# Gate projections on two column strips of TensorE, decode value projections on four

## The chip, the cores and the metric

One core of a Trainium2 chip runs the whole step as one program. The metric is the device time of one launch in microseconds (us), the median over runs of the same program. The hardware profiler recorded one further execution; rows below come from it, and their times count from the start of its span.

## What is computed

One inference step of a two-layer decoder for 256 prompt tokens and 32 decode tokens (8 sequences of 4), model width 1024, everything in fp32. Layer 0 is an mLSTM followed by a dense SwiGLU, layer 1 latent attention over a paged cache followed by a top-2-of-8 mixture of experts. The change touches only the projections at the head of layer 0:

```python
xn = rms_norm(x, g_norm)
proj = xn @ w_in                      # 1024 -> q 512, k 512, v 1024, o 1024, gates 16
q, k, v, o, gates = jnp.split(proj, [hq, 2 * hq, 2 * hq + hv, 2 * hq + 2 * hv], axis=-1)
gates = gates.astype(jnp.float32) + b_gate.astype(jnp.float32)
gates = GATE_CAP * jnp.tanh(gates / GATE_CAP)
logi = gates[..., :A_HEADS]           # 8 input gates
logf = jax.nn.log_sigmoid(gates[..., A_HEADS:])   # 8 forget gates
```

The chunkwise recurrence, the head norm, the output projection and all of layer 1 follow and are the same in both kernels.

## The kernel before

The five engines run five instruction streams, written out by hand in `build`, and meet only through semaphores; nothing plans the order. The normalised input `xn` is kept transposed: 8 chunks of 128 features on the partitions, 288 tokens along the free axis (`TOK` cuts them into two prompt tiles of 128 and one decode tile of 32). A product over 1024 features is eight matmuls that accumulate in one PSUM bank (`product`, lines 446 to 449). The trace shows two MATMUL records and two weight loads for each fp32 matmul.

TensorE's stream at the head of layer 0: the keys (`k0`, lines 479 to 488); the two gate products (491 and 492), each with 8 columns of `wg` as the stationary operand and 288 tokens moving, one into bank 4 and the next into bank 5; the queries (`q0`, 493 to 498); then for each half `n` of the value columns (513 to 522) a product for each token tile, with `xn` stationary (128, 128 and 32 columns) and 512 weight columns moving. After the first half `state_rows` (499 to 511) transposes gate rows that VectorE has made out of the gates. After the second half the keys are transposed to token order (525 to 529) and the loop over heads begins (594 to 611).

`out_d` and `done_d` hand bank 2 and bank 3 in turn to VectorE, which copies each value tile to `VX` (`take_values`, 1094 to 1098) and gives the bank back with `gd_free`. `out_a` and `done_a` do the same with banks 0 and 1 for ScalarE, which takes the query tiles (1566 to 1568). ScalarE turns the gate products into `rU` and `rE` (1560 to 1565), and after `state_rows` makes the exponentials of lines 1571 to 1578. Banks 6 and 7 aren't used between the first sum of squares (461) and the first `attend` (555). `oT`, at 5400 in the arena, is first written by `gate_copy` (1584), in the loop over heads.

SyncE's queue loads the weight chunks in the order k0, q0, v0, v1, o0, o1, out0, out1 and on into the feed-forward weights (1886 to 1911). Seven slots of 2 MB hold them, and the load of a chunk into a used slot waits until the last product with the old one has counted up (`release`). The constants come in one transfer (1873) ahead of the gains, which TensorE's first instruction waits for. GpSimd's queue waits for `gates_full` before it overwrites `wg` with the router weights (1789 and 1790).

Of the kernel before, what the change touches and what calls it, by code (L numbers as in the profile page):

```python
# [27 lines left out]
P = 128  # L28
D = 1024
DC = D // P  # L30
TP = 256
NB, NS = 8, 4
TS = NB * NS
T = TP + TS
TOK = [(0, P, 0), (P, P, 1), (TP, TS, 2)]
H = 8
HP = H // 2
DK, DV = 64, 128
CAP = 15.0
NOPE, ROPE = 128, 64  # L40
# [13 lines left out]
CW = 512  # L54
# [21 lines left out]
for _name, _rows in GAINS:  # L76
# [2 lines left out]


CONSTS = [("ident", P), ("ones", P), ("pmask", P), ("smask", (NB // 4) * TS), ("cos", T), ("sin", T),
          ("rot", ROPE), ("bsel", NB), ("eps", 1), ("one", 1)]
GB = 4
GROUPS = NB // GB
CG = 6
# [15 lines left out]
def build(nc, i, out):  # L101
    ALU = mybir.AluOpType
    ACT = mybir.ActivationFunctionType
    AX = mybir.AxisListType

    with ExitStack() as ctx:
# [17 lines left out]
        xn = sb("xn", [P, DC, T])  # L124
        cs = sb("cs", [P, CCOLS])
        gT = sb("gT", [P, GROWS])
        wg = sb("wg", [P, DC, 2 * H])
        cols = sb("cols", [P, 16])
        tiny = sb("tiny", [H, 32])
# [10 lines left out]
        bank = [ctx.enter_context(nc.psum_tensor(f"bank{n}", [P, 512], F32)) for n in range(5)]  # L140
# [14 lines left out]
        def area(at, *dims, rows=P):  # L155
            n = 1
            for d in dims:
                n *= d
            v = arena[0:rows, at:at + n]
            if len(dims) == 2:  # L160
                return v.rearrange("p (a b) -> p a b", a=dims[0])
            if len(dims) == 3:
                return v.rearrange("p (a b d) -> p a b d", a=dims[0], b=dims[1])
            return v
# [5 lines left out]
        qT, kT = area(3096, HP, T), area(4248, HP, T)  # L170
        Cp = area(17832, HP, DV + 1)
        oT = area(5400, DC, T)
        Ke = area(7704, 3, H * DK)
        Ce = area(9240, HP, NB, DV + 1)
        ac = area(13368, ACOLS)
# [2 lines left out]
        rU, rE, rA, rM, rZ = (area(14296 + T * k, T, rows=H) for k in range(5))  # L178
# [71 lines left out]
        def table(*dims):  # L250
# [16 lines left out]
        names = """ld_const ld_x ld_gain ld_tiny ld_wg ld_state ld_ac ld_pages ld_wr ld_gf  # L267
            gt_full gt_ready bg_ready x_full x_ready sq_ready ss_full std_ready xn_ready
            ga_full ga_free gd_full gd_free gates_full lf_ready rows_ready uT_full uT_ready e_ready
            qe_ready s_full D_made exp_done W_made nd_full hd_free kd_made og_full og_free sig_ready  # L270
            st_full st_free dn_ready hstd_ready hn_ready yt_full y_ready stored
            ckv_raw ckv_ready kr_ready cq_raw cq_ready ss2_full std2_ready sq2_ready
            uk_ready qn_ready rr_ready qr_ready rot_full ql_ready
# [6 lines left out]
        S = {n: sem(n) for n in names}  # L280
# [137 lines left out]
        def _(pe):  # L418
# [22 lines left out]
            def done_d(ins, last_of=None):  # L441
                ins.then_inc(S["gd_full"], 1)
                if last_of:
                    release[CH[last_of]] = (S["gd_full"], n_gd[0])

            def product(o, pairs):
                for n, (w, x) in enumerate(pairs):
                    ins = pe.matmul(o, w, x, start=(n == 0), stop=(n == len(pairs) - 1))  # L448
                return ins
# [19 lines left out]
            for m in range(DC):  # L469
                if m >= 2:  # L470
                    pe.wait_ge(S["x_ready"], m - 1)
                for t0, tn, tt in TOK:
                    ins = pe.transpose(bank[m % 2][:, t0:t0 + tn], xtok[0:tn, tt, m * P:(m + 1) * P],
                                       ident[0:tn, 0:tn])
# [6 lines left out]
            w = wview("k0", DC, CW)  # L481
            for m in range(HP):
                o = out_d()
                for k in range(DC):
                    if m == 0:
                        pe.wait_ge(S["xn_ready"], k + 1)
                    ins = pe.matmul(o[:, 0:T], w[:, k, m * P:(m + 1) * P], xn[:, k, :], start=(k == 0), stop=(k == DC - 1))  # L487
                done_d(ins, "k0" if m == HP - 1 else None)
            pe.wait_ge(S["ld_wg"], 16)
            pe.wait_ge(S["gt_ready"], 1)  # L490
            product(bank[4][0:H, 0:T], [(wg[:, k, 0:H], xn[:, k, :]) for k in range(DC)])
            product(bank[5][0:H, 0:T], [(wg[:, k, H:2 * H], xn[:, k, :]) for k in range(DC)]).then_inc(S["gates_full"], 1)
            arrived("q0")
            w = wview("q0", DC, CW)
            for m in range(HP):
                o = out_a()
                ins = product(o[:, 0:T], [(w[:, k, m * P:(m + 1) * P], xn[:, k, :]) for k in range(DC)])
# [15 lines left out]
            for n in range(2):  # L513
                name = f"v{n}"
                arrived(name)
                w = wview(name, DC, CW)
                for t0, tn, tt in TOK:
                    o = out_d()
                    ins = product(o[0:tn, :], [(xn[:, k, t0:t0 + tn], w[:, k, :]) for k in range(DC)])
                    done_d(ins, name if tt == 2 else None)  # L520
                if n == 0:
                    state_rows()


            for t0, tn, tt in TOK:
                o = out_d()
                for j in range(HP):
                    ins = pe.transpose(o[0:tn, j * P:(j + 1) * P], kT[:, j, t0:t0 + tn], ident)
# [83 lines left out]
            for h in range(H):  # L612
# [5 lines left out]
                o = bank[4 + h % 4]  # L618
# [4 lines left out]
            for m in range(DC):  # L623
                name = f"out{m // 4}"
                arrived(name)
                w = wview(name, DC, CW)
                o = out_d()
                for k in range(DC):
                    if m == 0:
                        pe.wait_ge(S["y_ready"], k + 1)  # L630
                    ins = pe.matmul(o[:, 0:T], w[:, k, (m % 4) * P:(m % 4 + 1) * P], oT[:, k, :], start=(k == 0), stop=(k == DC - 1))  # L631
# [4 lines left out]
            for h in range(FGU):  # L636
                pe.wait_ge(S["f_lo"], h + 1)
                w = [fview(wpart[:, h % STAGES, part, :], h) for part in range(2)]
                for q in range((FHALF[h][2] + P - 1) // P):
                    f = 2 * (h // 2) + q  # L640
                    rows = P if f < FT - 1 else FLAST
                    o = out_a() if h % 2 == 0 else out_d()
                    for k in range(DC):
                        if f == 0 and h == 0:
                            pe.wait_ge(S["xp_lo"], k + 1)
                        ins = split_product(o[0:rows, 0:T], [p[:, k, q * P:q * P + rows] for p in w],
                                            [xp[:, part, k, :] for part in range(2)], k == 0, k == DC - 1)
# [877 lines left out]
        def _(a):  # L1525
# [8 lines left out]
            def link(ins):  # L1534
                n_link[0] += 1
                ins.then_inc(S["achain"], 1)
                a.wait_ge(S["achain"], n_link[0])
# [22 lines left out]
            a.wait_ge(S["gates_full"], 1)  # L1560
            a.wait_ge(S["bg_ready"], 1)
            a.activation(rU, bank[4][0:H, 0:T], ACT.Tanh, bias=tiny[:, 2:3], scale=1.0 / CAP)
            link(a.activation(rE, bank[5][0:H, 0:T], ACT.Tanh, bias=tiny[:, 3:4], scale=1.0 / CAP))
            link(a.activation(rE, rE, ACT.Exp, scale=-CAP))
            a.activation(rE, rE, ACT.Ln, bias=c("one", H), scale=1.0).then_inc(S["lf_ready"], 1)
            for m in range(HP):
                o = in_a()
                a.activation(qT[:, m, :], o[:, 0:T], ACT.Copy, scale=DK ** -0.5).then_inc(S["ga_free"], 1)
            a.wait_ge(S["uT_full"], 1)
            a.wait_ge(S["dn_ready"], 1)  # L1570
            a.activation(eI.rearrange("p a b -> p (a b)"), bank[5][:, 0:HP * TS], ACT.Exp)
# [4 lines left out]
            a.activation(uT[0:TS, 2, H:2 * H], bank[4][0:TS, 48 + H:48 + 2 * H], ACT.Exp)  # L1576
            a.activation(emT[:, 0:16].rearrange("p (a b) -> p a b", a=2), rows3[:, :, 2 * H:3 * H], ACT.Exp)
            a.activation(emT[0:2 * TS, 16:20], bank[4][0:2 * TS, 80:80 + HP], ACT.Exp).then_inc(S["e_ready"], 1)

            def decay_exp(h):  # L1580
                a.wait_ge(S["D_made"], h + 1)
# [398 lines left out]
def shape_constants():  # L1980

    import numpy as np

    f = np.float32
    r = np.arange(P)
    t = np.arange(TS)
    parts = {
        "ident": np.eye(P), "ones": np.ones((P, P)), "rot": np.zeros((P, ROPE)), "bsel": np.zeros((P, NB)),
        "eps": np.full((P, 1), EPS), "one": np.ones((P, 1)),
        "pmask": np.where(r[None, :] <= r[:, None], 0.0, NEG),  # L1990
    }
    parts["smask"] = np.concatenate(
        [np.where((t[None, :] // NS == GB * g + r[:, None] // TS) & (t[None, :] % NS <= r[:, None] % NS), 0.0, NEG)
         for g in range(GROUPS)], axis=1)
    half = ROPE // 2
    parts["rot"][half + np.arange(half), np.arange(half)] = -1.0
    parts["rot"][np.arange(half), half + np.arange(half)] = 1.0
    parts["bsel"][t, t // NS] = 1.0
    pos = np.concatenate([np.arange(TP), PAST + t % NS]).astype(f)
    inv = (f(10000.0) ** (-np.arange(half, dtype=f) / f(half))).astype(f)  # L2000
    ang = (pos[:, None] * inv[None, :]).astype(f)
    for name, fn in (("cos", np.cos), ("sin", np.sin)):
        tab = fn(ang).astype(f).T
        parts[name] = np.concatenate([tab, tab, np.zeros((P - ROPE, T))])
    const = np.concatenate([parts[n] for n, _ in CONSTS], axis=1).astype(f)
    m = {
        "tri": np.where(r[:, None] <= r[None, :], 1.0, 0.0), "iota": np.tile(r, (P, 1)),
        "eidx": np.tile(np.arange(2 * E) // 2, (P, 1)), "kbase": np.tile(P * (1 + np.arange(2 * E) % 2), (P, 1)),
        "jidx": np.tile(np.repeat(np.arange(EXTRA), 2 * E), (P, 1)), "ebase": np.tile(P * np.arange(E), (P, 1)),
        "xbase": np.tile(P * (E - 1 - np.arange(E)), (P, 1)), "tok": np.stack([r, r + P, r + TP], axis=1),  # L2010
        "valid": np.stack([np.ones(P), np.ones(P), r < TS], axis=1),
    }
    mconst = np.concatenate([m[n] for n, _ in MCONSTS], axis=1).astype(f)
    tri = np.where(r[:, None] <= r[None, :], 0.0, NEG)
    own = np.full((P, TS), NEG)
    own[:TS] = np.where((t[:, None] // NS == t[None, :] // NS) & (t[:, None] <= t[None, :]), 0.0, NEG)
    selp = np.zeros((P, HP, P))
    for j in range(HP):
        selp[2 * j, j, :DK] = 1.0
        selp[2 * j + 1, j, DK:] = 1.0  # L2020
    aconst = np.concatenate([tri, np.zeros((P, P)), tri, own, selp.reshape(P, -1)], axis=1).astype(f)
    return {"const": const, "mconst": mconst, "aconst": aconst}
# [25 lines left out]
```

## Time and profile before

| | us |
|---|---|
| median of 3 runs | 1770.68 |
| lowest and highest run | 1770.49, 1771.25 |
| span of the profiled execution | 1772.1 |
| TensorE busy in it | 1647.0 |

Of the profiled execution the page gives the span and no other time. Busy time is summed over the whole span, in which the mixture of experts has the largest part; the head of layer 0, which the change touches, lies between about 20 and 125 us. So what a change there is worth is read from the stretch itself: from the chain of waits in order of time, and from the starts of successive instructions. A MATMUL record lasts longer than the step to the next one, since matmuls overlap in the array: what one costs is the step.

### The profile page before, as it was taken

Reading aid. Unit: us, or ns where it says so; the run is one execution under the profiler, and the core shown is the slowest. Engines: PE = TensorE matmul, PEld = TensorE weight load, DVE = VectorE, ACT = ScalarE, POOL = GpSimd, SP = SyncE. Lnnn points to the kernel's source line nnn. Section 1 sums busy time; section 2 is a strip of 40 time slices with the busy share of each in tenths; the row PEclk is TensorE's granted clock in tenths of the full one; section 3 lists DMA queues with packets and bytes.
Section 4 is the critical chain, followed back from the end, with each engine's and each line's share of the span. In section 5 each row is a group of like instructions: output and inputs, shape, how many; then the busy total and the mean of one; then the engine's idle time right before and its main releaser. Section 6 shows DMA issues by size and latency. Waiting matters only on the chain.

```text
span 1772.1 us, 23063 instructions
## 1 busy us (share of the span) xinstructions
PE 1647.0 (93%) x8284; PEld 1323.1 (75%) x8284; DVE 1151.1 (65%) x1157; ACT 924.6 (52%) x847; POOL 101.9 (6%) x146
## 2 busy tenths in 40 slices
PE   5999899999889989689999999999999999999993
PEld 3647679999755757568788788788787887887882
DVE  2223444544434632468888888888888888888886
ACT  1102324433201422057777777777777777777774
POOL 2001100001021100000000000000000000000001
PEclk9999799999989998789999999999999999999997
DMA  9803524346721134259999999999999999999993
GB/s 256 319 0 66 85 95 143 131 129 159 222 82 38 42 130 166 80 207 385 368 358 382 337 391 377 340 384 380 347 387 375 350 384 334 393 378 339 393 377 107
DMA packets 218910, 452.49 MB, mean 255 GB/s; under 512 B 11045, under 2 KB 45418, under 8 KB 218858
## 3 DMA queue, kind: packets, MB, share of 16 engines
q1 hardware_dynamic: 209034, 428.96, 67.5%
q0 software_dynamic: 8544, 22.26, 4.8%
q10 hardware_dynamic: 1280, 0.54, 0.2%
q8 instruction: 36, 0.59, 0.1%
q14 instruction: 16, 0.13, 0.0%
HBM read 440.33 MB, written 11.40 MB: 255 GB/s over the span
## 4 chain that ended last, share of the span: by engine, by line
PE 84%; DVE 6%; ACT 5%; issue 2%; DMA 2%; SPq 0%; POOL 0%; ACTq 0%; POOLq 0%; DVEq 0%
PE bank L452 17%; PE bank L454 16%; PE bank L453 16%; PE bank L448 10%; ACT wpart L1748 3%; PE wide L454 3%; PE wide L452 3%; PE wide L453 3%; DVE wpart L1016 2%; PE bank L631 2%; PE bank L888 2%; PE bank L769 1%; PE wide L968 1%; PE wide L461 1%; PE bank L487 1%
## 5 line engine op out<-in xcount | busy, mean ns | idle before, releaser
L1016 DVE TENSOR_TENSOR wpart<-mring,wpart 128x2048 fp32r<-128x2048 f32 x339 | 775.2, 2289 | 138.3 <-ACT wpart L1748 138.3
L1748 ACT ACTIVATE wpart<-mring 128x2048 fp32r<-128x2048 f32 x336 | 642.8, 1918 | 195.2 <-PE bank L454 101.2
L452 PE MATMUL bank<-wpart,xgp 128*128 128x512 f32 x896 | 357.1, 399 | 7.1 <-DVE wpart L1016 5.6
L454 PE MATMUL bank<-wpart,xgp 128*128 128x512 f32 x896 | 350.5, 391 | 0.0
L453 PE MATMUL bank<-wpart,xgp 128*128 128x512 f32 x896 | 350.0, 391 | 0.0
L452 PEld LDWEIGHTS bank<-wpart,xgp 128*128 128x128 f32 x896 | 168.8, 188 | 46.9 <-DVE wpart L1016 11.6
L454 PEld LDWEIGHTS bank<-wpart,xgp 128*128 128x128 f32 x896 | 168.7, 188 | 36.4
L453 PEld LDWEIGHTS bank<-wpart,xgp 128*128 128x128 f32 x896 | 169.1, 189 | 33.1
L452 PE MATMUL bank<-ffparts,wpart 128*128 128x288 f32 (+1 forms) x528 | 159.2, 301 | 4.8 <-DVE ffparts L1016 4.2
L453 PE MATMUL bank<-ffparts,wpart 128*128 128x288 f32 (+1 forms) x528 | 156.3, 296 | 0.0
L454 PE MATMUL bank<-ffparts,wpart 128*128 128x288 f32 (+1 forms) x528 | 155.8, 295 | 0.0
L1016 DVE TENSOR_TENSOR wpart<-ring,wpart 128x2048 fp32r<-128x2048 f32 (+4 forms) x46 | 75.8, 1663 | 85.2 <-ACT wpart L1545 85.2
L452 PEld LDWEIGHTS bank<-ffparts,wpart 128*128 128x128 f32 (+1 forms) x528 | 98.5, 186 | 8.6 <-issue 6.9
L452 PE MATMUL bank<-wpart,hhp 128*128 128x512 f32 x224 | 89.0, 398 | 11.4 <-DVE hhp L1016 11.4
L454 PEld LDWEIGHTS bank<-ffparts,wpart 128*128 128x128 f32 (+1 forms) x528 | 99.1, 188 | 0.0
L453 PEld LDWEIGHTS bank<-ffparts,wpart 128*128 128x128 f32 (+1 forms) x528 | 98.9, 187 | 0.0
L1545 ACT ACTIVATE wpart<-ring 128x2048 fp32r<-128x2048 f32 (+4 forms) x46 | 63.7, 1403 | 50.3 <-PE bank L454 27.6
L454 PE MATMUL bank<-wpart,hhp 128*128 128x512 f32 x224 | 87.4, 390 | 0.0
L453 PE MATMUL bank<-wpart,hhp 128*128 128x512 f32 x224 | 87.3, 390 | 0.0
L454 PE MATMUL wide<-wpart,hhp 128*128 128x512 f32 x224 | 87.3, 390 | 0.0
L452 PE MATMUL wide<-wpart,hhp 128*128 128x512 f32 x224 | 87.3, 390 | 0.0
L453 PE MATMUL wide<-wpart,hhp 128*128 128x512 f32 x224 | 87.2, 389 | 0.0
(367 smaller groups left out, 1852.4 us busy)
## 6 DMA issues: line engine op xcount, KB each, us to landing
mring<-in_w_gate_m SPq DMA_DIRECT2D x114, 1024.0 KB, 6.1
mring<-in_w_up_m SPq DMA_DIRECT2D x113, 1024.0 KB, 6.4
mring<-in_w_down_m SPq DMA_DIRECT2D x112, 1024.0 KB, 6.2
ring<-in_w_in_a SPq DMA_DIRECT2D x6, 2048.0 KB, 24.4
ring<-in_w_down_d SPq DMA_DIRECT2D x8, 1344.0 KB, 7.0
ring<-in_w_gate_d SPq DMA_DIRECT2D x5, 2048.0 KB, 8.0
ring<-in_w_up_d SPq DMA_DIRECT2D x5, 2048.0 KB, 8.0
ring<-in_cache_ckv SPq DMA_DIRECT2D x40, 128.0 KB, 2.1
```

The costliest lines, as they stand in the source:

```text
L448: ins = pe.matmul(o, w, x, start=(n == 0), stop=(n == len(pairs) - 1))
L452: pe.matmul(o, a[0], b[0], start=start, stop=False)
L453: pe.matmul(o, a[1], b[0], start=False, stop=False)
L454: return pe.matmul(o, a[0], b[1], start=False, stop=stop)
L461: ins = pe.matmul(bank[7][:, 0:T], ones, sq[:, m, :], start=(m == 0), stop=(m == chunks_ - 1))
L487: ins = pe.matmul(o[:, 0:T], w[:, k, m * P:(m + 1) * P], xn[:, k, :], start=(k == 0), stop=(k == DC - 1))
L631: ins = pe.matmul(o[:, 0:T], w[:, k, (m % 4) * P:(m % 4 + 1) * P], oT[:, k, :], start=(k == 0), stop=(k == DC - 1))
L769: ins = pe.transpose(bank[n % 2][0:rows, pg * P:(pg + 1) * P], src, ident)
L888: ins = pe.matmul(o[:, 0:T], w[:, k, (m % 4) * P:(m % 4 + 1) * P], xn[:, k, :], start=(k == 0), stop=(k == DC - 1))
L1016: return v.tensor_tensor(dst, src, high.bitcast(F32), ALU.subtract)
L1545: return a.activation(dst, src, ACT.Copy)
L1748: a.activation(wpart[:, stage(h), 0, :], mring[:, place(h % IH), :], ACT.Copy).then_inc(S["hi_ready"], 1)
```

## The change

The two gate products are interleaved, chunk by chunk, and their outputs lie in the same bank at partitions 0 to 7 and 32 to 39, that is on two column strips of the array. For the 32 decode tokens of each half of the value columns, the eight matmuls go to four strips, two on each, into bank 6 (first half) or 7 (second), ahead of the prompt tiles. The four partial sums lie on four groups of 32 partitions. ScalarE copies them to `vparts` (in the space of `oT`), and one matmul with the new constant `fold` (four stacked 32 by 32 identities) adds them up, after the prompt tiles and a wait for that copy. VectorE takes the result as it took the decode tile before. The constants grow from 1098 to 1130 columns.

```diff
-CONSTS = [..., ("rot", ROPE), ("bsel", NB), ("eps", 1), ("one", 1)]
+CONSTS = [..., ("rot", ROPE), ("bsel", NB), ("fold", TS), ("eps", 1), ("one", 1)]
...
+        vparts = [area(5400 + CW * n, CW) for n in range(2)]
...
-            product(bank[4][0:H, 0:T], [(wg[:, k, 0:H], xn[:, k, :]) for k in range(DC)])
-            product(bank[5][0:H, 0:T], [(wg[:, k, H:2 * H], xn[:, k, :]) for k in range(DC)]).then_inc(S["gates_full"], 1)
+            for k in range(DC):
+                pe.matmul(bank[4][0:H, 0:T], wg[:, k, 0:H], xn[:, k, :], start=(k == 0), stop=(k == DC - 1))
+                ins = pe.matmul(bank[4][32:32 + H, 0:T], wg[:, k, H:2 * H], xn[:, k, :], start=(k == 0), stop=(k == DC - 1))
+            ins.then_inc(S["gates_full"], 1)
...
-                for t0, tn, tt in TOK:
+                for k0 in range(0, DC, 4):
+                    for q in range(4):
+                        ins = pe.matmul(bank[6 + n][q * TS:(q + 1) * TS, :], xn[:, k0 + q, TP:T], w[:, k0 + q, :],
+                                        start=(k0 == 0), stop=(k0 == DC - 4))
+                ins.then_inc(S["vs_full"], 1)
+                for t0, tn, tt in TOK[0:2]:
                     o = out_d()
-                    ins = product(o[0:tn, :], [(xn[:, k, t0:t0 + tn], w[:, k, :]) for k in range(DC)])
-                    done_d(ins, name if tt == 2 else None)
+                    ins = product(o[:, :], [(xn[:, k, t0:t0 + tn], w[:, k, :]) for k in range(DC)])
+                    done_d(ins, name if tt == 1 else None)
+                pe.wait_ge(S["vp_ready"], n + 1)
+                o = out_d()
+                done_d(pe.matmul(o[0:TS, :], c("fold"), vparts[n], start=True, stop=True))
                 if n == 0:
                     state_rows()
...
-            link(a.activation(rE, bank[5][0:H, 0:T], ACT.Tanh, bias=tiny[:, 3:4], scale=1.0 / CAP))
+            link(a.activation(rE, bank[4][32:32 + H, 0:T], ACT.Tanh, bias=tiny[:, 3:4], scale=1.0 / CAP))
...
                 a.activation(qT[:, m, :], o[:, 0:T], ACT.Copy, scale=DK ** -0.5).then_inc(S["ga_free"], 1)
+            a.wait_ge(S["vs_full"], 1)
+            a.activation(vparts[0], bank[6][:, :], ACT.Copy).then_inc(S["vp_ready"], 1)
             a.wait_ge(S["uT_full"], 1)
...
             a.activation(emT[0:2 * TS, 16:20], bank[4][0:2 * TS, 80:80 + HP], ACT.Exp).then_inc(S["e_ready"], 1)
+            a.wait_ge(S["vs_full"], 2)
+            a.activation(vparts[1], bank[7][:, :], ACT.Copy).then_inc(S["vp_ready"], 1)
...
+    parts["fold"] = np.tile(np.eye(TS), (P // TS, 1))
```

## Rows read from the trace of the kernel before

**Rows 1.** The page: span and the chain that ended last, by engine.
```profile
span 1772.1 us, 23063 instructions
...
PE 84%; DVE 6%; ACT 5%; issue 2%; DMA 2%; SPq 0%; POOL 0%; ACTq 0%; POOLq 0%; DVEq 0%
```

**Rows 2.** Windows: stretch, its us, then busy us of PE, PEld, DVE, ACT, POOL; clock, DMA.
```profile
60.00:80.00 20.00, 20.00 (x75) 14.25 (x76) 7.03 (x31) 6.06 (x10) 3.06 (x5) 1.00 0.96 348
80.00:100.00 20.00, 20.00 (x70) 8.61 (x69) 4.17 (x6) 0.64 (x6) 0.00 (x0) 1.00 0.15 56
100.00:120.00 20.00, 20.00 (x49) 7.24 (x48) 2.03 (x5) 0.08 (x2) 0.00 (x0) 1.00 0.00 0
```

**Rows 3.** The chain that ended last, in order of time: start us, us, what.
```profile
52.14 3.98 PE bank L448 x16
56.12 3.88 PE wide L448 x16
60.00 36.43 PE bank L448 x112
...
98.98 20.93 PE bank L448 x48
...
124.67 5.64 PE bank L448 x16
...
132.60 4.08 PE bank L448 x16
```

**Rows 4.** VectorE's timeline: the copies of the second half's value tiles out of PSUM.
```profile
106.08 0.69 DVE L1097 COPY arena<-bank 128x512 f32<-128x512 f32 x1 [5.38 <-PE bank L448]
112.94 0.69 DVE L1097 COPY arena<-bank 128x512 f32<-128x512 f32 x1 [6.17 <-PE bank L448]
119.93 0.68 DVE L1097 COPY arena<-bank 32x512 f32<-32x512 f32 x1 [6.29 <-PE bank L448]
```

**Rows 5.** TensorE's timeline around 621 us: cached-key scores, four outputs of 32 partitions in turn.
```profile
621.22 3.64 PE L816 MATMUL wide<-ring,arena 128*32 128x512 f32 x32
624.68 0.31 PE L816 MATMUL wide<-arena 128*32 128x32 f32 x16
```

**Rows 6.** TensorE's timeline: the first state products, two outputs of 64 partitions, and what follows.
```profile
131.93 0.67 PE L582 MATMUL bank<-arena 128*64 128x129 f32 x8
132.53 0.75 PE L448 MATMUL bank<-xn,ring 128*128 128x288 f32 x2
```

**Rows 7.** TensorE's timeline: changes of form, gates to queries, and decode values to state rows.
```profile
58.86 1.13 PE L448 MATMUL wide<-xn,wg 128*8 128x288 f32 x4
59.92 1.00 PE L448 MATMUL bank<-xn,ring 128*128 128x288 f32 x3
...
94.55 1.88 PE L448 MATMUL bank<-ring,xn 128*32 128x512 f32 x4
96.36 0.58 PE L504 MATMUL bank<-cs,arena 8*128 8x8 f32 x8
```

**Rows 8.** ScalarE: a copy of a full PSUM bank (line 1693); its timeline around the state rows.
```profile
L1693 ACT ACTIVATE ring<-bank x24: 586/592/598, 578.8 to 649.9; 128x512 f32<-128x512 f32 x24
...
75.75 0.41 ACT L1568 ACTIVATE arena<-bank 128x288 f32<-128x288 f32 x1 [3.47 <-PE bank L448]
...
99.92 0.15 ACT L1578 ACTIVATE arena<-bank 64x4 f32<-64x4 f32 x1
```

**Rows 9.** SyncE's weight loads up to 130 us: line 1911; DMA issues of that stretch.
```profile
L1911 SPq DMA_DIRECT2D ring<-in_w_in_a x6: 422/5556/17813, 6.2 to 40.0; - x6
...
DMA to landing us min/median/max: 7.7/24.2/32.9
...
cs<-in_const SPq DMA_DIRECT2D x1, 549.0 KB, 11.4
```

**Rows 10.** Windows: two stretches at the lower clock (columns as in rows 2).
```profile
124.40:127.80 3.40, 3.40 (x10) 2.48 (x10) 2.58 (x6) 0.55 (x1) 0.00 (x0) 0.50 0.00 0
199.50:220.00 20.50, 16.31 (x68) 10.09 (x64) 9.83 (x23) 7.57 (x11) 5.46 (x8) 0.50 0.71 120
```

More of the change, by code:

```diff
@@ L81 @@
 CONSTS = [("ident", P), ("ones", P), ("pmask", P), ("smask", (NB // 4) * TS), ("cos", T), ("sin", T),
-          ("rot", ROPE), ("bsel", NB), ("eps", 1), ("one", 1)]
+          ("rot", ROPE), ("bsel", NB), ("fold", TS), ("eps", 1), ("one", 1)]
 GB = 4
@@ L269, in build @@
             ga_full ga_free gd_full gd_free gates_full lf_ready rows_ready uT_full uT_ready e_ready
-            qe_ready s_full D_made exp_done W_made nd_full hd_free kd_made og_full og_free sig_ready
+            qe_ready vs_full vp_ready s_full D_made exp_done W_made nd_full hd_free kd_made og_full og_free sig_ready
             st_full st_free dn_ready hstd_ready hn_ready yt_full y_ready stored
```

## The prediction

> **What bounds the kernel now.** I read the page first, for the engine that carries the end: 84% of the chain that ended last is TensorE's own time [rows 1]. That says which engine matters, not what this stretch is worth, so the windows come next: from 60 to 120 us TensorE is busy in all 60 us, at the full granted clock (1.00, the 2.4 GHz level), and the DMA engines, nearly full until 80 us, then fall idle [rows 2]. The chain in order of time closes the matter: in this stretch it goes from TensorE work to TensorE work, first gate product, second gate product, then 112 records of queries and first values, later 48 of the second values [rows 3]. No step of it waits for another engine until VectorE copies the last value tile at 119.93 us [rows 4]. So each step taken from TensorE here brings everything behind it forward, and the question is how many steps go.
>
> The price of a step is the distance between starts, not a record's length. A gate product is 16 records in 3.88 us, 0.243 us each [rows 3]. A value tile of 128 prompt tokens is the distance of two copies, 112.94 - 106.08 = 6.86 us, 16 records of 0.429 us. The decode tile behind it takes 119.93 - 112.94 = 6.99 us, though it fills 32 of 128 columns: as many steps, and 0.13 us more [rows 4].
>
> **Do strips run side by side?** The kernel already has the pattern. The cached-key scores give each group of four fp32 matmuls (32 stationary columns, 512 moving, 128 rows) four outputs 32 partitions apart, in one bank. Their 32 records take 624.68 - 621.22 = 3.46 us to the start of the next form; one after another, at 0.429, they would need 13.7 us [rows 5]. So one step of four costs 0.43 us, the price of one record. For two strips the nearest rows are the first state products: 8 records from 131.93 to 132.53 us, 0.60 us with both edges, where 129 columns at the gates' rate (0.243 x 129/288 = 0.109) would need 0.87 us in a row [rows 6]. Four steps of two are 0.44, which leaves 0.16 for the edges.
>
> **The edges.** Going from one form to another costs a little. Into the 32-column form: the 0.13 us above. Out of it: from 94.55 four records of 0.429 would end at 96.27, and the next form starts at 96.36, 0.09 us later. When what follows has 128 columns, its first record is also slow: three query records last 1.00 us, where two steps and one record length (0.49 + 0.40) make 0.89; so 0.09 + 0.11 = 0.20 us [rows 7].
>
> **The sum.** Gates: 32 records in 32 steps become 32 records in 16 steps of two; the edges at both ends stay. 16 x 0.243 = 3.88 us less.
>
> Values, for each half: the decode tile's 16 steps, 6.86 us, go. Its eight matmuls on four strips are 4 steps of four, 1.73 us (half of 3.46). The fold is one matmul with 512 columns moving, two steps, 0.86 us. The short form is now entered and left twice, so one entry and one exit to 128 columns are new: 0.13 + 0.20 = 0.33 us. Together 6.86 - 1.73 - 0.86 - 0.33 = 3.94 us less, and 7.88 us for both halves.
>
> The constants grow by 32 columns, 16 KB on 549. TensorE's first instruction waits for the gains queued behind them. If all of the 11.4 us to landing [rows 9] were bytes, that would be 0.34 us; if the queue hides it, nothing. I take 0.1 us, nearer to nothing, because most of that time passes before this transfer's turn.
>
> In all 3.88 + 7.88 - 0.1 = 11.7 us less. Against the profiled execution that is a span of 1760.4 after 1772.1. The median of the runs, 1770.68, is 1.4 us under that span, and I carry the difference over to it: 1759.0 us.
>
> **Edits costed at nothing, and their cover.** The two copies on ScalarE: a full bank takes 0.59 us there [rows 8]. The first stands behind the last query copy; it waits about 1.9 us into the value half and would be done by 2.5, while TensorE works on two prompt tiles, 13.7 us, before it waits for it. Queued behind that copy is only the wait for the state rows, some 14 us later. The second stands behind the exponentials that end at 99.92 us, 1 us after the second half starts at 98.98 [rows 3, 8], so it isn't late either, and the next work on ScalarE is in the loop over heads. Were that cover gone, each copy would cost its 0.59 us plus a semaphore turn.
>
> VectorE takes as many tiles as before. The copy of the second prompt tile (0.69 us) used to lie beside a 6.99 us decode tile; now it lies beside the fold, 0.13 + 0.86 us, and still fits before the fold's own copy, so the pause of TensorE at the key transposes stays as it is.
>
> Loads: the value weights are wanted 4 us earlier and the first output-gate weights about 12 us earlier, near 113 instead of 124.67. The last of the six loads of this matrix is issued at 40.0 us, and no load takes over 32.9 us to land: 72.9 us at the latest [rows 3, 9]. The queue's later loads wait for slots that TensorE frees and move with it; a value slot is even released one tile earlier. GpSimd's router load and the zero fills behind `gates_full` come 3.9 us earlier, into the same full DMA queue; what they delay are weights with some 40 us in hand.
>
> Nothing behind the stretch is tied to a time of its own: feed-forward weights, cache pages and expert weights are all requested on counts of finished work. So I expect the 11.7 us to reach the end.
>
> **A rule that speaks against it.** The scores' steady step gives the full factor of four [rows 5], but a burst here is only four steps long. The Trainium skill (TensorE: Matmul & The Clock Gate, Part 3, measured speedup) gives less for packing: 3 column tiles of 32 columns 2.38 times, 4 row tiles 3.07. Read as the price of each burst, that makes the decode part 6.86/3.07 = 2.23 us by an estimate from that page, 1.0 us less gain for both halves: 1760.0 instead of 1759.0. By the rows it is 1.73, and I stay with that: TensorE takes the tail of a burst into the next edge, which is priced above.
>
> **The rivals.**
>
> *Tails are paid in full.* Each burst ends with its last record's length beyond the step: for gates 0.40 - 0.24 = 0.16 us, and for values about the same. If nothing overlaps it, and the interleaved gates also lose an edge of 0.11 to 0.20, each of the three bursts costs up to 0.36 us more, 1.1 us in all: 1760.1 us; with twice that, 1761.2. The rule of the Trainium skill above would land there. For it: short bursts. Against: the priced edges already hold most of a tail [rows 7]. Chance 0.09.
>
> *The clock.* TensorE drops to 0.50, the 1.2 GHz level, for 3.4 us at the first gate tile of the heads, and for 20.5 us around the end of the mLSTM, where it is busy for 16.31 of 20.50 us [rows 10]. One short stretch on dense work costs 5.64 - 4.08 = 1.56 us: the first gate tile against a later one [rows 3]. The work just ahead of these stretches gets shorter, so they can shift or grow; two more give 1759.0 + 3.1 = 1762.1, one fewer 1757.4. For it: the stretch behind the change already has such drops. Against: the three runs differ by 0.8 us only. Chance 0.06.
>
> *A wait in place of the work.* If the fold waits for a late copy, or a load isn't there, gates' gain or one half's goes: about 1763. Rows 8 and 9 speak against it. Chance 0.03.
>
> *Strips run in turn*, so the change doesn't do what it says: the other side. The interleaving then buys nothing, and each change of strip costs an exit's 0.09 us [rows 7]. Gates: 16 changes, +1.4 us. Values: 16 steps as before, eight changes, fold and new edges, 0.7 + 0.86 + 0.33 = +1.9 us for each half. Together 5.2 us more: 1775.9. It decides from the point where a step of four costs over 6.86 - 0.86 - 0.33 = 5.67 / 4 = 1.42 us instead of 0.43, with no gain on the gates. Rows 5 and 6 speak plainly against it. Chance 0.03.
>
> **How the numbers follow.** My forecast, 1759.0, has the remaining 0.79. The range goes from 1756.5 (one low stretch fewer, 1.56, and edges at half their price, about 0.7) to 1762.5 (the first two rivals at their far ends). About 0.2%, 3.5 us, is what a measurement of this kernel can tell from no change. All cases but the last end over 3.5 us below, 0.97 of the chance; I move 0.03 of it to no change, for worse ends of the second and third. Faster 0.94, same 0.03, slower 0.03.
>
> **What would show it.** In the changed kernel's trace, the gates should start at about 52.1 and hand over to the queries near 56.0. The strips of a value half should show 16 records in 1.73 us, a step of four every 0.43; then two prompt tiles of 6.86; then a fold of two records without idle time for ScalarE ahead of it. The state rows should start near 88.5 instead of 96.36 [rows 7], and the first gate tile of the heads near 113 instead of 124.67 [rows 3]. Steps of 0.86 or 1.7 us, or TensorE idle ahead of the fold, would prove me wrong, as would the same lead at the heads and less of it at the end.

## The result, and the profile after

The change made the kernel slower: 1777.01 us, the median of 6 runs (1775.32 to 1780.85), after 1770.59 (6 runs, 1769.79 to 1771.96). The ratio is 1.0037, with a 95% interval of 1.0026 to 1.0048. The forecast was 1759.0. The profiled execution spans 1774.5 us after 1772.1 [rows 1]. (A run's time lies some 2 us above the span of the same execution, 1776.46 for 1774.5 here, so the execution profiled before was a long one, about 1774 by this estimate, where its median is 1770.59. That is why the spans differ by 2.4 us and the medians by 6.4.)

The head of layer 0 did what the prediction said. This is its chain in order of time (start us, us, what); lines 493 and 494 are the gate products, 522 the strips of the decode values, 531 the folds, 1108 VectorE's copies of the value tiles:

```profile
34.85 15.76 PE bank L488 x64
50.60 0.34 PE bank L493
...
54.59 15.72 PE bank L449 x64
70.31 1.85 PE wide L522 x16
72.16 13.93 PE bank L449 x32
86.09 0.97 PE bank L531 x2
...
89.61 1.85 PE wide L522 x16
91.47 13.93 PE bank L449 x32
105.40 0.99 PE bank L531 x2
106.41 0.69 DVE arena L1108
...
111.09 5.77 PE bank L449 x16
```

Its timeline shows the two strips of the gates, a step of two every 0.24 us from 50.53 to 54.18, and the queries right behind:

```profile
50.53 0.41 PE L493 MATMUL bank<-xn,wg 128*8 128x288 f32 x1
50.54 0.41 PE L494 MATMUL bank<-xn,wg 128*8 128x288 f32 x1
50.78 0.41 PE L493 MATMUL bank<-xn,wg 128*8 128x288 f32 x1
50.79 0.41 PE L494 MATMUL bank<-xn,wg 128*8 128x288 f32 x1
...
54.18 0.41 PE L494 MATMUL bank<-xn,wg 128*8 128x288 f32 x1
54.52 15.79 PE L449 MATMUL bank<-xn,ring 128*128 128x288 f32 x64
```

From the first gate record to the first gate tile of the heads it is now 111.09 - 50.60 = 60.5 us in the chain, where it was 124.67 - 52.14 = 72.5 [rows 3]. That is 12.0 us less; the sum had said 11.8 for this stretch. (The gates also start 1.5 us earlier. The 64 key records ahead of them take 15.76 us here, at a granted clock of 1.00, and took 17.45 in the execution before, where the granted clock was 0.64 from 34.69 to 38.00 us. Of the change only the larger transfer of constants lies ahead of them, and in the experiments below the gates start anywhere from 50.6 to 54.2 us, the latest with no instruction changed, so I don't count that difference as its doing.)

So the time was lost later. Which stretch grew? The grouped rows of the page, before and then after, show it (line, engine, operation, names, shapes, count, then busy us and mean ns of one; TensorE's lines 452 to 454 have become 453 to 455):

```profile
L452 PE MATMUL bank<-wpart,xgp 128*128 128x512 f32 x896 | 357.1, 399 | 7.1 <-DVE wpart L1016 5.6
L454 PE MATMUL bank<-wpart,xgp 128*128 128x512 f32 x896 | 350.5, 391 | 0.0
...
L453 PE MATMUL bank<-ffparts,wpart 128*128 128x288 f32 (+1 forms) x528 | 156.3, 296 | 0.0
```
```profile
L453 PE MATMUL bank<-wpart,xgp 128*128 128x512 f32 x896 | 360.3, 402 | 6.7 <-DVE wpart L1027 5.2
L455 PE MATMUL bank<-wpart,xgp 128*128 128x512 f32 x896 | 355.0, 396 | 0.0
...
L454 PE MATMUL bank<-ffparts,wpart 128*128 128x288 f32 (+1 forms) x528 | 156.3, 296 | 0.0
```

The matmuls of the feed-forward (`ffparts`) are what they were. Each matmul record of the experts is 3 to 5 ns longer, 402 after 399 and 396 after 391, though no line of the diff touches an expert. (An expert product is three matmuls over the high and low parts of its two operands, `split_product`; the three lines are those.) Their first and last starts say what that comes to. The rows for the tile `xgp` from 740 us on, before and after (duration min/median/max in ns, then first and last start in us; the count at the end is of a sample), for the third of the three split matmuls:

```profile
L454 PE MATMUL bank<-wpart,xgp x896: 388/389/628, 762.4 to 1728.9; 128*128 128x512 f32 x180
```
```profile
L455 PE MATMUL bank<-wpart,xgp x896: 390/397/632, 745.8 to 1731.4; 128*128 128x512 f32 x180
```

The experts start 16.6 us earlier and take 985.6 us from first to last where they took 966.5: 19.1 us more. (Of the 16.6, 12.0 are the head and 1.5 the keys; the other 3 come behind the head, in work that the diff doesn't change.) TensorE's timeline in the middle of a run of them shows the step, before and after:

```profile
1023.89 0.39 PE L452 MATMUL bank<-wpart,xgp 128*128 128x512 f32 x1
1024.12 0.39 PE L453 MATMUL bank<-wpart,xgp 128*128 128x512 f32 x1
1024.34 0.39 PE L454 MATMUL bank<-wpart,xgp 128*128 128x512 f32 x1
1024.57 0.39 PE L452 MATMUL bank<-wpart,xgp 128*128 128x512 f32 x1
...
1025.25 0.39 PE L452 MATMUL bank<-wpart,xgp 128*128 128x512 f32 x1
```
```profile
1017.04 0.39 PE L453 MATMUL bank<-wpart,xgp 128*128 128x512 f32 x1
1017.27 0.40 PE L454 MATMUL bank<-wpart,xgp 128*128 128x512 f32 x1
1017.51 0.39 PE L455 MATMUL bank<-wpart,xgp 128*128 128x512 f32 x1
1017.74 0.40 PE L453 MATMUL bank<-wpart,xgp 128*128 128x512 f32 x1
...
1018.44 0.39 PE L453 MATMUL bank<-wpart,xgp 128*128 128x512 f32 x1
```

From first to last shown, two rounds of the three lines, six steps, took 1.36 us, 0.227 each; now they take 1.40 us, 0.233 each. No wait has come in (the idle time ahead of these matmuls is 6.7 us after 7.1 in the rows above): it is the same work at a slower step. In the experts the weights are the moving operand (`wpart`), the tokens or the hidden values (`xgp`, `hhp`) the stationary one.

### The profile page after: what moved, and what is told of

It reads as the page before. It is cut to its first block, busy times and chain, and to the rows that moved or that the text cites. A ratio compares the mean times of both kernels' runs of the same rounds, so it can differ in the third digit from the quotient of the medians.

```text
span 1774.5 us, 23073 instructions
## 1 busy us (share of the span) xinstructions
PE 1651.1 (93%) x8288; PEld 1316.6 (74%) x8288; DVE 1151.2 (65%) x1157; ACT 926.2 (52%) x849; POOL 102.4 (6%) x146
## 4 chain that ended last, share of the span: by engine, by line
PE 84%; DVE 6%; ACT 5%; issue 3%; DMA 2%; SPq 0%; POOL 0%; ACTq 0%; POOLq 0%; DVEq 0%
PE bank L453 17%; PE bank L455 17%; PE bank L454 17%; PE bank L449 9%; ACT wpart L1763 3%; PE wide L454 3%; PE wide L455 3%; PE wide L453 3%; DVE wpart L1027 2%; PE bank L899 2%; PE bank L642 2%; PE bank L780 1%; PE wide L979 1%; PE wide L462 1%; PE bank L488 1%
## 5 line engine op out<-in xcount | busy, mean ns | idle before, releaser
L453 PE MATMUL bank<-wpart,xgp 128*128 128x512 f32 x896 | 360.3, 402 | 6.7 <-DVE wpart L1027 5.2
L455 PE MATMUL bank<-wpart,xgp 128*128 128x512 f32 x896 | 355.0, 396 | 0.0
L454 PE MATMUL bank<-wpart,xgp 128*128 128x512 f32 x896 | 354.6, 396 | 0.0
L453 PE MATMUL bank<-wpart,hhp 128*128 128x512 f32 x224 | 90.5, 404 | 10.7 <-DVE hhp L1027 10.7
L455 PE MATMUL bank<-wpart,hhp 128*128 128x512 f32 x224 | 88.9, 397 | 0.0
L454 PE MATMUL bank<-wpart,hhp 128*128 128x512 f32 x224 | 87.9, 393 | 0.0
```

What stands on the lines that cost most here:

```text
L453: pe.matmul(o, a[0], b[0], start=start, stop=False)
L454: pe.matmul(o, a[1], b[0], start=False, stop=False)
L455: return pe.matmul(o, a[0], b[1], start=False, stop=stop)
```

## The experiments

Three causes were possible. **A**: the fold constant made the constants' tensor 128 bytes wider on each partition, so all tensors allocated behind it lie 128 bytes higher; `xgp` and `hhp` are behind it, `wpart` ahead of it. **B**: the new instructions or semaphores, by their place in the program. **C**: the moment at which the expert part starts.

**The shift alone, in the kernel before.**

```diff
         cs = sb("cs", [P, CCOLS])
+        sb("pad", [P, 32])
```

> The kernel before with an unused tensor of 32 columns behind the constants: every tensor behind them lies 128 bytes higher, as in the changed kernel, and not one instruction is new. Theory A (the place in memory of the experts' stationary operands xgp and hhp sets the step of the expert matmuls): the step goes from 227 to about 229 and 238 ns, 4032 steps of about 5 ns more, some 19 us: 1790. Theory B (the new instructions or semaphores, by their place in the program) and theory C (the moment at which the expert part starts): no change, 1770.6, step 227.

1790.26 us after 1772.33, ratio 1.0101 (1.0076 to 1.0126). Not one instruction is new, and 18 us are lost.

```profile
L455 PE MATMUL bank<-wpart,xgp x896: 388/393/628, 762.1 to 1746.6; 128*128 128x512 f32 x180
```

**The change without the shift.** The fold's product reads `foldc` in place of the column block of the constants, and TensorE's first wait counts its transfer too.

```diff
-          ("rot", ROPE), ("bsel", NB), ("fold", TS), ("eps", 1), ("one", 1)]
+          ("rot", ROPE), ("bsel", NB), ("eps", 1), ("one", 1)]
...
         idu = sb("idu", [P, 3, 8], U32)
+        foldc = sb("foldc", [P, TS])
...
+            sp.dma_start(foldc[:, :], i["foldc"]).then_inc(S["ld_gain"], 16)
```

> The changed kernel, but the fold constant is a tensor of its own behind all others, loaded by a transfer of its own of 16 KB, so that no other tensor moves. Theory A: the expert step is 227 ns again, and the gain at the head is left: about 1758 (1777 less 19). Theories B and C: the expert step stays at 229 and 238 ns, and the time near 1777.

1760.64 us after 1772.33, ratio 0.9933 (0.9911 to 0.9956), and the experts' stretch is back at 967.3 us:

```profile
L456 PE MATMUL bank<-wpart,xgp x896: 387/389/628, 748.3 to 1715.6; 128*128 128x512 f32 x180
```

**The semaphores alone.** `vs_full vp_ready` were declared in the kernel before and not used.

> The kernel before with the two new semaphores declared at the same place in the list and never used: all later semaphores have numbers two higher, no tensor and no instruction moves. Theory A and theory C: 1770.6, step 227. The part of theory B that blames the semaphores' numbers: about 1790.

1772.18 us after 1772.33, ratio 0.9997 (0.9986 to 1.0008). With this B and C have fallen. The first run has no new instruction and loses 18 us, the second has nearly all of them and loses nothing; and in the first the experts start at their old time and take the longer step, in the second they start early and take the old one.

**The change with a shift of 256 bytes.**

```diff
         cs = sb("cs", [P, CCOLS])
+        sb("pad", [P, 32])
```

> The changed kernel with 32 more unused columns behind the constants, so that xgp and hhp lie 256 bytes above their place in the kernel before. Theory A, if only the place within 256 bytes counts: step 227 and about 1758. Theory A, if it is something finer or coarser: any other step than with 128 bytes, or the same. Theories B and C: 1777.

1758.33 us after 1772.33, ratio 0.9923 (0.9899 to 0.9948). A shift of 256 bytes costs nothing where 128 cost 18 us, so the place counts within 256 bytes, and one unused tensor of 32 columns turns the changed kernel from slower into faster.

```profile
L456 PE MATMUL bank<-wpart,xgp x896: 387/389/628, 745.6 to 1712.7; 128*128 128x512 f32 x180
```

**Whose place?** Several tensors moved that the experts work on, so the next runs move them apart, in the kernel before. In its allocation `wpart` lies at byte 82048 of each partition and `xgp` at 212352; the distance is 130304, 509 times 256. `hhp` is 8192 behind `xgp`. The first run moves only the stationary operands, by 128 bytes:

```diff
         ybuf = sb("ybuf", [P, D])
+        sb("pad", [P, 32])
```

> The kernel before with 32 unused columns behind ybuf: of all tensors that the experts' matmuls read only xgp and hhp, their stationary operands, lie 128 bytes higher; the constants and the arena keep their places. Theory A1 (the place of the stationary operand itself, within 256 bytes): step 229 and 238 ns, about 1790. Theory A2 (its distance from the moving operand wpart, within 256 bytes): the same, 1790. Theory A3 (another tensor of the arena that VectorE or ScalarE works on): 1771, step 227.

The second moves only `wpart` of the two:

```diff
+        sb("pad", [P, 32])
         wpart = sb("wpart", [P, STAGES, 2, HALFW], F32R)
...
-        sb("below", [P, ARENA - 3 * D - 4 * CW])
+        sb("below", [P, ARENA - 3 * D - 4 * CW - 32])
```

> The kernel before with 32 unused columns ahead of wpart and 32 columns fewer ahead of ybuf: the moving operand wpart lies 128 bytes higher, xgp and hhp stay where they were (the tensors between them move too). Theory A1: step 227 and 1771. Theory A2: step 229 and 238, about 1790. Theory A3: about 1790, since the arena moves.

The third moves both, by leaving out the second half of that diff:

> The kernel before with 32 unused columns ahead of wpart: moving and stationary operands both lie 128 bytes higher, their distance is that of before. Theory A1: about 1790. Theory A2: 1771, step 227. Theory A3: about 1790.

Stationary alone: 1790.07 us, ratio 1.0101 (1.0072 to 1.0131). Moving alone: 1788.47, ratio 1.0092 (1.0063 to 1.0122). Both: 1772.61, ratio 1.0002 (0.9990 to 1.0015), all after 1771.51. In this order:

```profile
L455 PE MATMUL bank<-wpart,xgp x896: 390/394/628, 760.7 to 1746.1; 128*128 128x512 f32 x180
```
```profile
L455 PE MATMUL bank<-wpart,xgp x896: 388/394/628, 758.8 to 1743.8; 128*128 128x512 f32 x180
```
```profile
L455 PE MATMUL bank<-wpart,xgp x896: 387/389/628, 761.1 to 1728.4; 128*128 128x512 f32 x180
```

That settles it for A2, the distance. Either operand alone makes the step slow, both together leave it as it was; in the third run the arena moved too, and nothing came of it. What counts is the distance between the stationary and the moving operand. (The second run moved `xT`, `xn` and the constants along with `wpart`. The runs alone don't tell these four apart, but `wpart` is the only one of them that the slowed matmuls read.)

**Which distances?** The pad behind `ybuf` was made 16, 48 and 8 columns wide.

> The kernel before with 16 unused columns behind ybuf: xgp and hhp lie 64 bytes higher. Theories A1 and A2, if the place counts in blocks of 128 bytes: 1771 and a step of 227 where the 64 bytes don't count, or about 1790 where the operand now reaches into one block more. If it counts more finely: a step between 227 and 233 ns, or another one.

> The kernel before with 48 unused columns behind ybuf: xgp and hhp lie 192 bytes higher. Theory A2 (the distance of stationary and moving operand, within 256 bytes, sets the step): between 227 and 233 ns, most likely 233 as with 64 and 128 bytes, so about 1790. If only some distances cost, 227 and 1771. If another distance is better than a whole 256 bytes, a step under 226.

> The kernel before with 8 unused columns behind ybuf: xgp and hhp lie 32 bytes higher. Theory A2, if every distance but whole 256 bytes costs: 233 ns, about 1790. If 64-byte blocks count: 227 ns and 1771, or as with 64 bytes.

1794.43 us at 64 bytes after 1771.51 (ratio 1.0126, 1.0097 to 1.0155), and one run each, after 1772.49, of 1779.19 at 192 and 1794.33 at 32. The rows, in this order:

```profile
L455 PE MATMUL bank<-wpart,xgp x896: 388/394/632, 761.6 to 1748.2; 128*128 128x512 f32 x180
```
```profile
L455 PE MATMUL bank<-wpart,xgp x896: 388/392/632, 760.6 to 1734.6; 128*128 128x512 f32 x180
```
```profile
L455 PE MATMUL bank<-wpart,xgp x896: 387/396/632, 764.0 to 1750.1; 128*128 128x512 f32 x180
```

First to last start of these matmuls, by how far the distance is from a whole 256 bytes:

| bytes | us | kernels |
|---|---|---|
| 0 | 966.5 to 967.7 | before, two semaphores, both moved, change unshifted, change shifted by 256, and the two runs of the next part |
| 32 | 986.1 | stationary alone |
| 64 | 986.6 | stationary alone |
| 128 | 984.5 to 985.6 | changed kernel, shift alone, stationary alone, moving alone |
| 192 | 974.0 | stationary alone |

No distance tried was better than a whole 256 bytes. My guess for 192, 233 ns and 1790, was wrong: that one costs less than half as much as the others.

**The two parts of the change.** Gates only, with no tensor moved:

> The kernel before with the gate products on two strips and nothing else of the change; no tensor moves. If the sum of the prediction holds: 3.9 us less than before, 16 steps of 0.24 us between the keys and the queries, expert step 227. If the strips ran in turn: no gain, 32 steps.

1768.39 us after 1772.49, ratio 0.9972 (0.9961 to 0.9984): 4.1 us less. From its first gate record at 51.15 the chain comes to the queries at 55.14 us: 4.0 us where there were 7.9 [rows 3].

```profile
51.15 0.34 PE bank L492
...
55.14 36.44 PE bank L448 x112
```

Values only, with the shift made up to 256 bytes:

> The changed kernel with the gate products as before, and 32 more unused columns behind the constants, so that the experts' operands are a whole 256 bytes apart. If the sum of the prediction holds: 7.9 us less than before, expert step 227. If a burst's tail is paid in full: 5.8 to 6.8 less. If the strips ran in turn: 2 to 4 us more.

1763.58 us after 1772.49, ratio 0.9953 (0.9936 to 0.9969): 8.9 us less, with the gates at their old price in the chain:

```profile
51.72 3.98 PE bank L450 x16
55.70 3.88 PE wide L450 x16
59.58 15.72 PE bank L450 x64
75.30 1.85 PE wide L521 x16
77.15 13.93 PE bank L450 x32
91.08 0.97 PE bank L530 x2
```

The two make 13.0 us, and the changed kernel at either harmless place gained 11.7 and 14.0. Single runs of one kernel lie up to 6 us apart, so these agree.

## Why the prediction was wrong

**The step that failed** is the costing of the constants: "The constants grow by 32 columns, 16 KB on 549 ... I take 0.1 us". I priced the transfer and not the place. The same 32 columns moved every tensor behind them by 128 bytes, and with that the distance between the two operands of 4032 expert matmul records. That term was +0.1 in the sum and measures +18 to +19 us: 17.9 in the run with the shift alone, 19.1 in the experts' rows of the changed kernel. With it the sum is 1770.7 - 11.8 + 18 to 19 = 1777 to 1778, and 1777.0 was measured. With the operands a whole 256 bytes apart, the same change measured 1760.64 and 1758.33, for the forecast of 1759.0.

The sentence "Nothing behind the stretch is tied to a time of its own" held, and I drew too much from it: the experts do start 16.6 us earlier. I looked for waits that could take the gain back. The loss is no wait; it is in the step of instructions that the diff doesn't name, and all four rivals looked elsewhere. One of the signs of being wrong did come: "the same lead at the heads and less of it at the end". The forecast of "slower" at 0.03 stood for strips in turn, which didn't happen.

**What held.** Gates: 16 steps of two at 0.24 us; 3.88 us forecast, 3.9 in the chain of the gates alone. Strips: 1.85 us from the first record to the prompt tiles, 1.73 forecast and 0.13 of edge. Fold: 0.97 and 0.99, forecast 0.86 and 0.13 of edge. The two prompt tiles behind the strips: 13.93 for 2 x 6.86 and 0.20 of edge. The whole stretch: 12.0 for 11.8. The rule of the Trainium skill (TensorE: Matmul & The Clock Gate, Part 3, measured speedup), read as the price of each burst, gave an estimate of 2.23 us for the strips. The trace has 1.85 with the edge, so the rows decided rightly there.

**Covers.** ScalarE's copies lay where the prediction put them, and TensorE didn't wait for either. ScalarE's timeline: they end at 72.83 and 92.13 us, and the folds start at 86.09 and 105.40.

```profile
72.23 0.60 ACT L1581 ACTIVATE arena<-wide 128x512 f32<-128x512 f32 x1 [1.47 <-PE wide L522]
...
91.53 0.60 ACT L1593 ACTIVATE arena<-wide 128x512 f32<-128x512 f32 x1 [0.82 <-PE wide L522]
```

VectorE took the second prompt tile beside the fold, as forecast: its copy runs from 105.44 to 106.13, and the fold's own copy starts at 106.41.

```profile
105.44 0.69 DVE L1108 COPY arena<-bank 128x512 f32<-128x512 f32 x1 [6.17 <-PE bank L449]
106.41 0.68 DVE L1108 COPY arena<-bank 32x512 f32<-32x512 f32 x1 [0.28 <-PE bank L531]
```

**The clock** was no part of the loss. The experts run at the full granted clock in both kernels, 1.00 from 900 to 1100 us, and the stretch of 20.5 us at the lower level [rows 10] is 17.1 us here (windows: stretch, its us, then busy us of PE, PEld, DVE, ACT, POOL; clock, DMA):

```profile
186.70:203.80 17.10, 13.13 (x54) 8.07 (x55) 9.65 (x23) 6.00 (x11) 4.81 (x8) 0.50 0.69 115
```

## What to carry to other kernels

A diff that grows or adds a tensor moves every tensor allocated behind it; before its instructions are priced, ask which hot loop reads an operand that moves and another that doesn't. When a gain at one place doesn't reach the end, and no wait has grown, compare the mean of each form of instruction between the two traces: 5 ns on each of 4032 records were 19 us here. A pad, 32 columns here, is then both the test and the cure.

## What the runs showed of the hardware

The step of the experts' matmuls (128 by 128 stationary, 512 columns moving, the fp32r split products) depends on the distance between the stationary and the moving operand in a partition: 0.227 us at a whole 256 bytes, about 0.233 at 32, 64 or 128 bytes more, between them at 192. Each of 32 and 192 is one run. The Trainium skill (TensorE: Matmul & The Clock Gate, Part 2, step by step) gives TensorE two independent read ports and says that loading the next weights takes no bandwidth from the running matmul. In these runs the two aren't independent for this form: moving either operand alone costs 17 to 19 us, moving both nothing. Whether the loads take bandwidth or the two reads meet in another way wasn't shown.

For other forms, moving a tensor by 128 bytes is no test. The slices of `xn` and of `ffparts` lie 288 columns, 1152 bytes, apart, which is four and a half times 256, so in every kernel each second slice is already 128 bytes off, and a shift only changes which. Their steps don't follow it. In the trace of the kernel before, the steps inside a prompt value tile (plain fp32, `xn` stationary, 512 columns moving) are 0.429 to 0.430 us, whichever chunk of `xn` they read, and the feed-forward's matmuls (split as the experts' are, `wpart` stationary, 288 columns of `ffparts` moving) take a mean step of 0.133 us for even and odd slices alike. Which difference of form makes the experts' matmuls react wasn't tried.
